# Attention with product, bias and row minimum in one VectorE operation, and SBUF buffers on a grid of 64 words

### What is the reference?

```python
def diff_attention(q, k, v, rel_bias, lam):
    Bsz, H, S = q.shape[:3]
    DV = v.shape[-1]
    nb = S // Q_BLOCK
    scale = DIFF_QK_DIM ** -0.5
    k1 = k[..., 0, :]
    k2 = k[..., 1, :]
    qb = jnp.moveaxis(q.reshape(Bsz, H, nb, Q_BLOCK, 2, DIFF_QK_DIM), 2, 0)
    k_pos = jnp.arange(S)

    def block(args):
        qblk, bi = args
        q_pos = bi * Q_BLOCK + jnp.arange(Q_BLOCK)
        rel = q_pos[:, None] - k_pos[None, :]
        mask = rel >= 0
        bias = jnp.moveaxis(rel_bias[t5_bucket(rel)], -1, 0).astype(jnp.float32)

        def probs(qi, ki):
            logits = jnp.einsum('bhqd,bhkd->bhqk', qi, ki).astype(jnp.float32) * scale + bias
            return jax.nn.softmax(jnp.where(mask, logits, -jnp.inf), axis=-1)

        a = probs(qblk[..., 0, :], k1) - lam * probs(qblk[..., 1, :], k2)
        return jnp.einsum('bhqk,bhkv->bhqv', a.astype(v.dtype), v)

    out = lax.map(block, (qb, jnp.arange(nb)))
    return jnp.moveaxis(out, 0, 2).reshape(Bsz, H, S, DV)

# in hybrid_mixer, behind it
    o = diff_attention(dq, dk, dv, rel_bias, lam)
    o = rms_norm(o.transpose(0, 2, 1, 3), subln_w) * (1.0 - lam_init)

# one layer of the first block
        x = x + 0.5 * swiglu_ffn(rms_norm(x, ffn1_norm_w[l]), ...)
        x = x + hybrid_mixer(rms_norm(x, mix_norm_w[l]), ...)
        x = x + 0.5 * swiglu_ffn(rms_norm(x, ffn2_norm_w[l]), ...)
```

### What does the change do?

`al` starts each buffer of 512 words or more at a multiple of 64 words of the region; small buffers are moved together to the front, and the mixer's cuts of its large buffer move to multiples of 64 words. In the attention, one `tensor_tensor_reduce` reads scores and bias, writes minus their scaled sum and the row minimum of that; it takes the place of the product, the maximum and the negation. The bias is scaled by the root of 32 where it is made, ScalarE's exponential has the scale -1 and waits for each half by itself. The joining of both halves is one operation in place of two, with the opposite sign and without the first row's reciprocal, which ScalarE's last copy applies; the sign goes into the norm's weight.

```diff
--- before.py
+++ after.py
@@ -18,6 +18,7 @@
 NF = FF // 128
 BIG = 1.0e30
 MEM_AT = 16512
+LINE = 64
 EPS = 1e-6
 NSLOT = 4
 SLOT = 2048
@@ -246,7 +247,10 @@
         self.sel = al(512)
         self.coff, cn = offsets(COLS)
         self.roff, rn = offsets(ROWS)
-        self.cols, self.rows = al(cn), al(rn)
+        self.rows, self.cols = al(rn), al(cn)
+        self.MOD = v3(al(96), 48)
+        self.A1, self.A2, self.Ac = al(8), al(8), al(8)
+        self.ms, self.warm = al(8), al(8)
         self.sw = v3(self.fr(al(1024)), 32)
         self.swh, self.swl = self.sw[:, :, 0:16], self.sw[:, :, 16:32]
         self.xT = v3(al(4096), 8)
@@ -256,10 +260,7 @@
         self.b4f = al(2048)
         self.bias4 = v3(self.b4f, 4)
         self.ctxS = v3(al(1024), 8)
-        self.MOD = v3(al(96), 48)
-        self.A1, self.A2, self.Ac = al(8), al(8), al(8)
         self.two = [al(512), al(512)]
-        self.ms, self.warm = al(8), al(8)
         self.nacc = self.rstd
         self.low = al(4096)
         self.units = al(3 * 2048)
@@ -283,6 +284,8 @@
         return h[:, :]
 
     def al(self, n):
+        if n >= 512:
+            self.top = (self.top + LINE - 1) // LINE * LINE
         a = self.top
         self.top += (n + 7) // 8 * 8
         assert self.top <= self.NM, (self.top, self.NM)
@@ -704,8 +707,8 @@
             c0, n = ((0, 512), (512, 128))[i]
             for h in range(4):
                 e.wait_ge(self.P.at(("F", i, h)), self.dma["k_neg"].at(0))
-                tt(e, self.F[:, h, c0:c0 + n], k.bank[4 + h][:, 0:n], self.neg[:, c0:c0 + n], ALU.add).then_inc(
-                    *self.V.tick(("F", i, h)))
+                stt(e, self.F[:, h, c0:c0 + n], k.bank[4 + h][:, 0:n], 32.0 ** 0.5, self.neg[:, c0:c0 + n], ALU.mult,
+                    ALU.add).then_inc(*self.V.tick(("F", i, h)))
         elif name == "silu":
             e.wait_ge(self.S.at("tanh"))
             stt(e, self.crow, self.tmp, 1.0, self.crow, ALU.add, ALU.mult).then_inc(*self.V.tick("silu"))
@@ -724,7 +727,7 @@
         elif name == "MOD":
             self.consts(e)
             for l in range(2):
-                for n, s in ((f"mn_{l}", 0.5), (f"sl_{l}", 0.2 + 0.6 * math.exp(-0.3 * l))):
+                for n, s in ((f"mn_{l}", 0.5), (f"sl_{l}", -0.2 - 0.6 * math.exp(-0.3 * l))):
                     ts(e, k.row(n), k.row(n), s, ALU.mult).then_inc(*self.V.tick(("row", n)))
             e.wait_ge(self.V.at(("mod", 47, 0)))
             for dst, at, c, n in ((k.A1, 8, 0, "norm1"), (k.A2, 32, 0, "norm2"), (k.Ac, 8, 1, "norm1")):
@@ -1564,27 +1567,27 @@
         self.dcol = al(64)
         self.den, self.mx = [al(8), al(8)], [al(16) for _ in range(3)]
         self.lam, self.lamp, self.bia = al(8), al(64), al(128)
-        r = al(15392)
+        r = al(15424)
         cut = lambda at, n: r[:, at:at + n]
         tri = lambda at: [cut(at + a, b - a) for a, b in self.WIDE]
         self.xbc, self.z = v3(cut(0, 4128), 8), v3(cut(0, 2048), 4)
-        self.XS, self.CB, self.Es = v3(cut(4128, 2048), 4), tri(6176), [tri(7456), tri(8736)]
-        self.Ys = v3(cut(10016, 2048), 4)
-        self.qk, self.V1 = v3(cut(12064, 2048), 4), cut(14112, 1040).rearrange("p (t h c) -> p t h c", t=4, h=4)
-        self.Mrow, self.crow, self.Ym = cut(2064, 512), cut(2576, 512), v3(cut(3088, 1024), 4)
-        self.sq = cut(2064, 1024)
-        self.dqk, self.Sd = v3(cut(4128, 2048), 4), [tri(6176), tri(7456)]
-        self.E, self.dg = [cut(8736, 512), cut(9248, 512)], [cut(9760, 128), cut(9888, 128)]
-        self.Lg = [[cut(12064 + 1024 * i, 512), cut(12576 + 1024 * i, 512)] for i in range(3)]
-        self.dvt, self.mo, self.Yd = v3(cut(6176, 1024), 4), v3(cut(7456, 1024), 4), v3(cut(8736, 1024), 4)
-        self.cvt, self.dg2, self.small_to = k.two, k.two, cut(12064, 512)
+        self.XS, self.CB, self.Es = v3(cut(4160, 2048), 4), tri(6208), [tri(7488), tri(8768)]
+        self.Ys = v3(cut(10048, 2048), 4)
+        self.qk, self.V1 = v3(cut(12096, 2048), 4), cut(14144, 1040).rearrange("p (t h c) -> p t h c", t=4, h=4)
+        self.Mrow, self.crow, self.Ym = cut(2112, 512), cut(2624, 512), v3(cut(3136, 1024), 4)
+        self.sq = cut(2112, 1024)
+        self.dqk, self.Sd = v3(cut(4160, 2048), 4), [tri(6208), tri(7488)]
+        self.E, self.dg = [cut(8768, 512), cut(9280, 512)], [cut(9792, 128), cut(9920, 128)]
+        self.Lg = [[cut(12096 + 1024 * i, 512), cut(12608 + 1024 * i, 512)] for i in range(3)]
+        self.dvt, self.mo, self.Yd = v3(cut(6208, 1024), 4), v3(cut(7488, 1024), 4), v3(cut(8768, 1024), 4)
+        self.cvt, self.dg2, self.small_to = k.two, k.two, cut(12096, 512)
         self.units()
         self.hp = k.parts(k.hTf, k.low)
-        places = [cut(at + 512 * i, 512) for at, n in ((4224, 11), (12576, 5)) for i in range(n)]
+        places = [cut(at + 512 * i, 512) for at, n in ((4224, 11), (12608, 5)) for i in range(n)]
         self.raw = [(k.fr(places[2 * c]), k.fr(places[2 * c + 1])) for c in range(8)]
         self.order = (2, 3, 0, 1, 4, 5, 6, 7)
         self.opp = {c: (k.fr(cut(at, 512)), k.fr(cut(at + 512, 512))) for c, at in
-                    zip(self.order, (0, 1024, 3088, 7456, 4128, 5152, 8736, 12064))}
+                    zip(self.order, (0, 1024, 3136, 7488, 4160, 5184, 8768, 12096))}
         self.items = []
         win = k.A["win"][l]
         for kind, name, first, n in (("fm", "xbc", 2, 4), ("fm", "qk", 0, 2), ("tok", "V1", 8, 1), ("fm", "dqk", 6, 2),
@@ -2021,7 +2024,8 @@
             u = n - 3
             h, t = u // 4, u % 4
             e.wait_ge(P.at(("yd", u)))
-            e.h.copy(self.Yd[:, t, h * 64:h * 64 + 64], B[7][:, 0:64]).then_inc(*S.tick(("yd", u)))
+            act(e, self.Yd[:, t, h * 64:h * 64 + 64], B[7][:, 0:64], ACT.Copy, scale=self.mx[u % 3][:, 6:7]).then_inc(
+                *S.tick(("yd", u)))
         if 2 <= n < 18:
             u = n - 2
             w = (u % 4 + 1) * 128
@@ -2029,10 +2033,10 @@
             e.h.copy(self.Lg[u % 3][1][:, 0:w], B[6][:, 0:w]).then_inc(*S.tick(("AT", u)))
         if n < 16:
             w, m = (n % 4 + 1) * 128, self.mx[n % 3]
-            e.wait_ge(V.at(("neg", n)))
             for c in range(2):
                 L = self.Lg[n % 3][c]
-                act(e, L[:, 0:w], L[:, 0:w], ACT.Exp, m[:, 2 + c:3 + c], acc=m[:, 4 + c:5 + c]).then_inc(*S.tick(("ex", n, c)))
+                e.wait_ge(V.at(("L", n, c)))
+                act(e, L[:, 0:w], L[:, 0:w], ACT.Exp, m[:, 2 + c:3 + c], -1.0, acc=m[:, 4 + c:5 + c]).then_inc(*S.tick(("ex", n, c)))
 
     def diff_dve(self, e, n):
         P, S, V, B = self.P, self.S, self.V, self.k.bank
@@ -2042,11 +2046,9 @@
             e.wait_ge(S.at(("ex", u, 1)))
             e.h.reciprocal(m[:, 6:8], m[:, 4:6]).then_inc(*V.tick(("rsum", u)))
             e.wait_ge(V.at(("rsum", u)))
-            tt(e, m[:, 8:9], m[:, 7:8], self.lam[:, 5:6], ALU.mult).then_inc(*V.tick(("lamr", u)))
+            stt(e, m[:, 8:9], m[:, 4:5], m[:, 7:8], self.lam[:, 5:6], ALU.mult, ALU.mult).then_inc(*V.tick(("lamr", u)))
             e.wait_ge(V.at(("lamr", u)))
-            ts(e, L[1][:, 0:w], L[1][:, 0:w], m[:, 8:9], ALU.mult).then_inc(*V.tick(("second", u)))
-            e.wait_ge(V.at(("second", u)))
-            stt(e, L[0][:, 0:w], L[0][:, 0:w], m[:, 6:7], L[1][:, 0:w], ALU.mult, ALU.subtract).then_inc(*V.tick(("Aw", u)))
+            stt(e, L[0][:, 0:w], L[1][:, 0:w], m[:, 8:9], L[0][:, 0:w], ALU.mult, ALU.subtract).then_inc(*V.tick(("Aw", u)))
         if n < 16:
             h, t, x = n // 4, n % 4, n % 3
             w, m = (t + 1) * 128, self.mx[x]
@@ -2056,13 +2058,8 @@
                     e.wait_ge(P.at(("yd", n - 3)))
                 elif n == 0:
                     e.wait_ge(self.bias_in.at(0), P.at(("pv", 3)))
-                stt(e, self.Lg[x][c][:, 0:w], B[2 + c][:, 0:w], 32.0 ** -0.5, self.k.bias4[:, h, 512 - w:512], ALU.mult,
-                    ALU.add).then_inc(*V.tick(("L", n, c)))
-            for c in range(2):
-                e.wait_ge(V.at(("L", n, c)))
-                e.h.reduce_max(m[:, c:c + 1], self.Lg[x][c][:, 0:w], AX).then_inc(*V.tick(("max", n, c)))
-            e.wait_ge(V.at(("max", n, 1)))
-            ts(e, m[:, 2:4], m[:, 0:2], -1.0, ALU.mult).then_inc(*V.tick(("neg", n)))
+                e.h.tensor_tensor_reduce(self.Lg[x][c][:, 0:w], B[2 + c][:, 0:w], self.k.bias4[:, h, 512 - w:512], -32.0 ** -0.5,
+                                         3.0e38, ALU.add, ALU.min, m[:, 2 + c:3 + c]).then_inc(*V.tick(("L", n, c)))
 
     def act(self, e):
         k, P, S, V, B = self.k, self.P, self.S, self.V, self.k.bank
@@ -2944,7 +2941,7 @@
         self.wk = [x[0:32, 0:256] for x in self.ex]
         self.vals, self.vT, self.ixf, self.idxf, self.iot = al(64), al(8), al(8), al(64), al(512)
         self.later, self.first_won, self.far, self.best = al(8)[:, 0:1], al(8), al(16), al(8)
-        self.rev = al(128)
+        self.rev, self.ms = al(128), al(16)
         assert k.top <= at + 6144
```

(1 more changed line is left out.)

### Where does the old version spend its time?

How to read it: one execution, slowest core, us unless ns; L and a number is a source line. 1 busy time by engine, 2 the same in 40 slices (tenths; PEclk the granted TensorE clock), 3 DMA queues, 4 the chain that set the end, 5 groups by cost and what they waited for, 6 DMA issues and landing times.

```text
span 3240.4 us, 41691 instructions
## 1 busy us (share of the span) xinstructions
PE 3040.0 (94%) x17048; PEld 2334.6 (72%) x17048; DVE 1719.7 (53%) x3256; ACT 1047.9 (32%) x2136; POOL 217.1 (7%) x165
## 2 busy tenths in 40 slices
PE   8999999889999999999999889999899998898887
PEld 6888778768888878888778778888687987333333
DVE  5876684575555555555673565444655665222112
ACT  4222344353332242333444342222343453000002
POOL 0000022230000000000022220000001010000000
PEclk9999999899999999999999899999899889899999
DMA  5544411112222222212211112222212005999997
GB/s 197 194 184 177 156 65 40 40 53 99 94 108 91 91 91 79 79 69 76 91 65 40 40 52 91 91 98 85 91 58 78 2 2 222 377 422 423 422 423 330
DMA packets 66311, 444.41 MB, mean 137 GB/s; under 512 B 7492, under 2 KB 7748, under 8 KB 19656
## 3 DMA queue, kind: packets, MB, share of 16 engines
q1 hardware_dynamic: 61632, 425.75, 34.2%
q10 hardware_dynamic: 2792, 9.43, 0.8%
q0 software_dynamic: 1696, 6.55, 0.5%
HBM read 436.20 MB, written 5.51 MB: 136 GB/s over the span
## 4 chain that ended last, share of the span: by engine, by line
PE 72%; DVE 12%; DMA 6%; ACT 5%; SPq 3%; issue 1%; POOL 0%; ACTq 0%; DVEq 0%
PE ps L180 71%; DVE b L200 6%; DMA b<-in_eg 5%; DVE b L190 4%; SPq L154 3%; ACT b L206 2%; DVE b L195 1%; ACT b L205 1%; ACT b L411 1%; PE ps L309 1%; DVE b L2063 1%; DVE b L196 1%; DMA h_scratch<-b 0%; POOL b L190 0%; DMA b<-in_xt 0%
## 5 line engine op out<-in xcount | busy, mean ns | idle before, releaser
L180 PE MATMUL ps<-b,b 128*128 128x512 f32 (+10 forms) x13750 | 2752.2, 389 | 138.9 <-DVE b L190 54.0
L180 PEld LDWEIGHTS ps<-b,b 128*128 128x128 f32 (+5 forms) x13750 | 2076.9, 184 | 779.2 <-issue 296.8
L190 DVE TENSOR_TENSOR b<-b,b 128x512 f32<-128x512 f32 (+10 forms) x742 | 612.0, 829 | 285.7 <-ACT b L411 168.2
L411 ACT CAST b<-b 128x1024 fp32r<-128x1024 f32 (+2 forms) x408 | 391.2, 961 | 414.2 <-PE ps L180 326.8
L190 DVE TENSOR_TENSOR b<-ps,b 128x64 f32<-128x64 f32 (+5 forms) x613 | 211.3, 361 | 266.8 <-PE ps L180 214.2
L180 PE MATMUL ps<-b 64*64 64x64 f32 (+10 forms) x2848 | 248.1, 276 | 30.1 <-ACT b L2029 16.4
L190 POOL TENSOR_TENSOR b<-b,b 128x1024 fp32r<-128x1024 f32 (+3 forms) x112 | 183.2, 1653 | 1329.7 <-ACT b L411 901.7
L180 PEld LDWEIGHTS ps<-b 64*64 64x64 f32 (+3 forms) x2848 | 211.2, 159 | 62.6 <-issue 21.0
L200 DVE SCALAR_TENSOR_TENSOR b<-ps,b 128x512 f32<-128x512 f32 (+3 forms) x272 | 142.4, 546 | 165.7 <-PE ps L180 140.2
L206 ACT ACTIVATE b<-b 128x512 f32<-128x512 f32 (+7 forms) x287 | 152.9, 539 | 219.8 <-DVE b L200 172.7
L190 DVE TENSOR_TENSOR b<-b,ps 128x512 f32<-128x512 f32 (+1 forms) x114 | 77.1, 678 | 254.6 <-PE ps L180 251.7
(11 more groups left out here) (106 smaller groups left out, 568.5 us busy)
## 6 DMA issues: line engine op xcount, KB each, us to landing
b<-in_eg SPq DMA_DIRECT2D x64, 1024.0 KB, 26.2
b<-in_eu SPq DMA_DIRECT2D x64, 1024.0 KB, 26.9
b<-in_ed SPq DMA_DIRECT2D x64, 1024.0 KB, 26.8
b<-in_wg SPq DMA_DIRECT2D x44, 1024.0 KB, 4.8
b<-in_wu SPq DMA_DIRECT2D x44, 1024.0 KB, 4.8
b<-in_win SPq DMA_DIRECT2D x40, 1024.0 KB, 4.8
b<-in_wd SPq DMA_DIRECT2D x48, 768.0 KB, 4.3
b<-in_wmod SPq DMA_DIRECT2D x24, 1024.0 KB, 6.0
```

The lines of the kernel that those rows point to most:

```text
L180: return e.h.matmul(out, l, r, start=start, stop=stop)
L190: return e.h.tensor_tensor(out, a, b, op)
L411: e.h.copy(hi, src).then_inc(*self.S.tick(("hi", i)))
```

### How fast was the old version?

| | before |
|---|---|
| time, median of 3 runs (lowest, highest) | 3242.6 us (3240.42, 3243.59) |
| profiled execution, its own time | 3242.19 us |
| span of the profile | 3240.4 us |
| mean granted TensorE clock | 0.966 |
| PE busy | 3040.0 us, 94% |
| DVE busy | 1719.7 us, 53% |
| ACT busy | 1047.9 us, 32% |
| POOL busy | 217.1 us, 7% |

### Did it help?

Run time went down by 1.3%.

| | before | after |
|---|---|---|
| time, median of 4 runs (lowest, highest) | 3243.1 us (3240.42, 3244.19) | 3200.28 us (3198.21, 3202.45) |
| span of the profile | 3240.4 us | 3200.6 us |
| PE busy | 3040.0 us | 3012.7 us |
| DVE busy | 1719.7 us | 1676.3 us |
| mean granted TensorE clock | 0.966 | 0.965 |

The ratio is 0.9868, 95% interval 0.9856 to 0.9879: 42.8 us less.

What follows compares the result with a forecast made beforehand. It took no single engine to bound the attention, where waits pass between PE and DVE, and PE to bound the dense stages. 3242.6 - 23 (attention) - 2 (layout) = 3218 us, range 3196 to 3236.

Steps and rivals of the forecast that it cites:

- What leaves the path in the attention: Both attentions: row maxima, negations and second-half scalings leave the chain of waits, at most 40 us; 23 us taken as gain.
- two thirds: Both attentions: about two thirds of the 35 us left after 5 us for readouts comes back, 23 us.
- PE takes over as the bound: Attention stretches: PE's idle is 37 us, dense matmuls, exponentials and casts stand between units, so not all 35 us returns.
- What the fused operation costs: Attention on DVE: priced like the present product plus a readout, 0.085 us each, 64 times, 5 us partly on the path.
- What the layout does: Dense stages: DVE operations are not the bound there, PE is; 0 to 5 us less, 2 in the middle.
- The counter-case in the forecast: Fused operation at half rate, about 0 from attention; addresses slow matmuls 1%, 28 us more, 3270; slower by over 0.2%: 0.06.

### Why was the prediction right in the attention and wrong about the layout?

The kernel was forecast at 3218 us, 25 us faster, within 3196 to 3236; it took 3200.28, 43 us faster. The direction and the range held. The sum was 18 us short, and the short term is the layout, which brought 24 us against the 2 forecast. That the range held all the same is luck, as far as the layout goes: 3200.28 lies 4 us above its lower end.

**Main cause.** Two independent gains of about equal size. In one set of runs, in which the kernel before took 3247.2 us, it took 3222.0 us with only the attention changed, 25 us less, and 3223.3 us with only the buffers moved, 24 us less. The attention gains because the fused operation takes the row maxima and their negation off the path between the engines; the layout gains because TensorE's steps in the gate and up blocks went from 233.34 to 226.67 ns.

**What leaves the path in the attention: right.** The forecast let 23 us arrive, two thirds of the maxima, negations and scalings that the chain of waits held, less the readouts. Measured: 25 us with the attention alone. The reasoning holds in the main: PE takes over as the bound. In the chain from 604 us TensorE's two lines went from 27% to 69%, and PE's idle time in both stretches from 37 to 19 us. Two thirds was a guess, though, and only 18.4 of the 27 us by which the two stretches shrank are idle time of PE. The other 8.7 are busy time, 131.4 us in place of 140.0, and nothing in the forecast foresaw them: the granted clock in the stretches rose from 0.84 and 0.83 to 0.94 and 0.89. So the closeness of 23 to 25 is in part luck. Of the parts, the fused operation carries most: with it taken apart again the kernel took 17 us more by the medians and 13 by the ratios, and the two attentions together, from the first to the last reciprocal of each, 155.3 us, where the four traces with the new attention have 129.2 to 137.3. With only the joining taken apart they took 139.9 us and the whole time did not change beyond its interval, so the joining's share is not shown.

**What the fused operation costs: right.** It was priced like the product it replaces, plus a readout of 0.085 us. It took 687 ns for 512 columns, the plain product 689, and the readout 82 ns. The Trainium skill (VectorE: DVE Perf Modes, section "Two Vector instructions with no wait between them") says that an operation which also writes its accumulator out is two instructions; the trace agrees, with 64 readouts beside 64 fused operations.

**What the layout does: the step that failed.** The forecast gave it 0 to 5 us, 2 in the middle, because it asked only whether VectorE's operations get shorter, and VectorE is no bound in the dense blocks. That half is true: its 128x1024 operations take 1225 ns in both traces. But TensorE, the bound there, reads SBUF as well. Its step from one 128x512 matmul to the next in the gate and up blocks was 233.34 ns before and is 226.67 now, at full granted clock in both. Summed over the kernel that is 31 us. The counter-case in the forecast had the right lever, "the new addresses slow the matmuls by 1%", with the wrong sign: 200 us of the last SwiGLU block hold 866 matmuls before and 884 with the layout alone, 2% more.

**Both rates stood in the trace before.** In the same SwiGLU block the down products stepped every 226.67 ns and the gate and up products every 233.34, with the same shapes and the same clock. In a down block weights and activations both start 160 bytes past a multiple of 256, counted in the region; in a gate or up block the weights and the activations' low part start at 160 and their high part hT at 128. Equal remainders ran fast, unequal ones slow, and the change makes all of them equal. The two blocks differ in other things as well, so this alone is a hint; the next two kernels test it.

**It is the difference that counts, not the grid.** With the whole region moved by 32 bytes, so that no large buffer starts at a multiple of 64 bytes, the kernel took 3199.4 us with steps of 226.67 ns. With hT, the activations' high part, moved by 32 bytes against all other large buffers it took 3217.2 us in the same set of runs, and the gate and up blocks were back at 233.34 ns. There the steps were longer at all three matmuls of a split product, also at the one that streams the low part, and hT itself had the same remainder by 256 bytes in both kernels. The Trainium skill (TensorE: Matmul & The Clock Gate, section "Step-by-step: what each phase is for") says that TensorE reads SBUF through two independent ports, one for the streamed operand and one for the weights. Read so, their addresses should not matter to each other; here a difference of 32 bytes costs 6.7 ns of 227. Which two reads meet, two neighbouring streams or a stream and a weight load, was not tried, nor any difference but 32 bytes.

**Why 31 us of shorter steps give less.** In the kernel with the layout alone the steps are 31.2 us shorter. Its median is 24 us lower in its set of runs; its profiled execution is 19 us shorter than the profiled one of the kernel before, from another set. Between these two traces, which give the 31.2, the shortening arrives in full from 700 to 1600 and from 1900 to 2300 us of the trace before: 20.3 us of shorter steps, 20.5 us less time. What is missing lies elsewhere. Up to 470 us, 7.4 us of shorter steps brought 3.9. From 1600 to 1800 us, around the start of the second mixer, 1.0 us of shorter steps went with 3.2 us more time, at 31 us of half clock where there were 24. The two attentions took 2.6 us longer, at 65 us of half clock where there were 58. Behind 2300 us, 1.8 us of shorter steps brought nothing. The chain of waits from 50 to 380 us, before, with the layout alone and in the kernel after:

```profile
by line: PE ps L180 94.8%; DVE b L190 1.5%; DVE b L719 1.1%; DVE b L200 0.8%; ACT b L206 0.7%; issue 0.3%; ACT b L411 0.3%; ACT b L1490 0.2%; ACTq L680 0.2%; ACTq L682 0.1%; ACTq L681 0.1%; DVEq L117 0.0%; ACTq L117 0.0%
```

```profile
by line: PE ps L181 93.5%; DVE b L191 1.9%; DVE b L722 1.1%; DVE b L201 1.0%; ACT b L207 0.9%; issue 0.7%; ACT b L414 0.3%; ACT b L1493 0.2%; ACTq L683 0.2%; ACTq L682 0.1%; ACTq L685 0.1%; ACTq L684 0.1%; DVEq L118 0.0%; ACTq L118 0.0%
```

```profile
by line: PE ps L181 62.9%; DVE b L191 9.8%; DVE b L722 9.2%; DMA b<-in_wu 4.3%; DVE b L201 2.7%; DMA b<-in_wd 2.5%; DMA b<-in_wg 2.3%; issue 2.1%; ACT b L414 1.8%; ACT b L1493 1.1%; ACT b L207 0.9%; ACTq L683 0.2%; ACTq L685 0.1%; ACTq L684
```

Only with the whole change do VectorE and the weights' DMAs hold a large part of this chain; with the layout alone TensorE holds 93.5% of it, so that they took over there is not shown as a reason. In all three traces TensorE is busy 325.6 to 327.0 of these 330 us. The missing time goes with more half clock in three of the four places, but what causes it is open.

### What carries over to other kernels?

When a change moves buffers, ask what it does to the engine that is the bound, TensorE's reads included, and look for two blocks of the same shape and clock that step at different rates: that difference is a gain that waits to be taken. Give the operands that TensorE reads one after another, weights and activations, high and low parts, equal remainders by 256 bytes, as here; whether a smaller modulus would do, no run shows. One buffer that is 32 bytes off cost 12 to 18 us of 3200. And on an attention that hands over between engines, fold the row extreme into the operation that reads the scores: it came at no more than the plain product and an 82 ns readout.

### What did the runs show of the hardware?

- The start of SBUF operands relative to each other sets TensorE's pace: 226.67 ns for a 128x512 float32r matmul with equal remainders, 233.34 ns on average with the activations' high part off by 32 bytes against their low part and the weights, both at full granted clock. The Trainium skill (TensorE: Matmul & The Clock Gate, section "Step-by-step: what each phase is for") puts a step of 512 columns at 216 ns; here the steps of the quicker blocks are 226 and 227 ns.
- Shortening one engine's part of an alternating stretch also raised the granted clock in it, from 0.84 and 0.83 to 0.94 and 0.89. Counted over both attentions, TensorE ran at half clock for 58 to 65 us in the three traces with the row maxima as operations of their own, and for 20 to 48 us in the five with the fused operation.
- The same kernel, moved by 32 bytes as a whole, took 3188.02 us in one execution and 3198.69 to 3200.89 in three, with a granted clock of 0.971 in the first and 0.966 to 0.970 in the others.
